# Trainium2, 8 cores: two units of the DeltaNet inversion alternate over two slots, the scans follow one slot later, and the unread matmuls are left out

### Which function is being tuned?

```python
def gated_delta_chunked(q, k, v, g, beta, s0):
    ...
    decay = jnp.exp(jnp.where(incl, gc[..., :, None] - gc[..., None, :], -jnp.inf))
    kb = kc * bc[..., None]
    lower = jnp.where(strict, jnp.einsum('bnhik,bnhjk->bnhij', kb, kc) * decay, 0.0)
    a_mat = lower + jnp.eye(CHUNK, dtype=lower.dtype)
    rhs = jnp.concatenate([vc * bc[..., None], kb * jnp.exp(gc)[..., None]], axis=-1)
    sol = lax.linalg.triangular_solve(a_mat, rhs, left_side=True, lower=True, unit_diagonal=True)
    u, w = sol[..., :dv], sol[..., dv:]
    attn = jnp.einsum('bnhik,bnhjk->bnhij', qc, kc) * decay
    ...
    def step(s, xs):
        qg_i, kd_i, u_i, w_i, attn_i, gl_i = xs
        v_new = u_i - jnp.einsum('bhck,bhkv->bhcv', w_i, s)
        o = jnp.einsum('bhck,bhkv->bhcv', qg_i, s) + jnp.einsum('bhij,bhjv->bhiv', attn_i, v_new)
        s = s * jnp.exp(gl_i)[..., None, None] + jnp.einsum('bhck,bhcv->bhkv', kd_i, v_new)
        return s, o
```

### What does the change do?

- The inversion of a unit takes two slots. In slot `n`, unit `n - 1` does steps 1 to 4 at `u` = 0, 2, 4, 6 and unit `n - 2` does steps 5 to 7 at `u` = 1, 3, 5. Steps 1 to 4 keep banks `i` and `j` and the buffers `CQP[0]`, `CHR[0]`; steps 5 to 7 use bank `k` for the square and for U, bank `j` for the product and W, and `CQP[1]`, `CHR[1]`. Semaphores `ib_*` and `jb_*` count the second half.
- The scan of a unit moves from slot `n - 2` to `n - 3`, in group B too; `KD`, `QG`, `KBG` and `VB` are made a slot later than before, `ATT` gets a fourth buffer, the key products move from `u` = 1 to 3 and their copy from 2 to 4, GpSimd's products from 3 to 5. The outputs' norm and transposes follow a slot later.
- The unread matmuls in `pe_fill` are left out.

```diff
     if 1 <= it <= 8:
-        g += [(3, 1, 'f2', ('ea', it - 1, 0)), (3, 5, 'f2', ('ea', it - 1, 1))]
+        g += [(4, 3, 'f2', ('ea', it - 1, 0)), (4, 5, 'f2', ('ea', it - 1, 1))]
...
     def pe_fill(e, n, u):
 
         it, s = n // 8, n % 8
-
-        if 0 <= it <= 6 and s >= 4 and (s, u) != (7, 7):
-            if (s, u) == (4, 0):
-                e.wait_ge(sem('f0_fr'), FPOS[('m', it, 0)])
-            for kc in range(4):
-                e.matmul(PS['f0'][:, 128:512], IDB[:], hT[:, kc, 0:384], start=True, stop=True)
...
     def pe_mix(e):
...
-                m, ci = n - 2, u // 4
+                m, ci = n - 3, u // 4
                 if 0 <= m < NA and u % 4 == 0:
                     c = 2 * m + ci
                     if ci == 0:
-                        e.wait_ge(sem('j_ev'), 6 * m + 6)
+                        e.wait_ge(sem('jb_ev'), 3 * m + 3)
...
-                m, k = n - 1, u + 1
-                if 0 <= m < NA and k <= 6:
+                m, k = n - 1, u // 2 + 1
+                if 0 <= m < NA and u % 2 == 0:
                     p = m % 2
                     if k == 1:
                         e.wait_ge(sem('mlr'), m + 1)
                         if m >= 1:
-                            e.wait_ge(sem('i_ev'), 6 * m)
+                            e.wait_ge(sem('i_ev'), 4 * m)
                         P, Q = MLR[p][:, 0], MLR[p][:, 1]
                     else:
-                        e.wait_ge(sem('i_ev'), 6 * m + k - 1)
-                        P, Q = CQP[(k - 1) % 2][:, 1], CQP[(k - 1) % 2][:, 0]
-                    R = MLR[p][:, 2] if k == 2 else CHR[(k - 1) % 2][:]
+                        e.wait_ge(sem('i_ev'), 4 * m + k - 1)
+                        P, Q = CQP[0][:, 1], CQP[0][:, 0]
...
                     if k >= 2:
-                        if k > 2 or m >= 1:
-                            e.wait_ge(sem('j_ev'), 6 * m + k - 2)
+                        R = MLR[p][:, 2] if k == 2 else CHR[0][:]
+                        if m >= 1:
+                            e.wait_ge(sem('jb_ev'), 3 * (m - 1) + k - 1)
+                        if k >= 3:
+                            e.wait_ge(sem('j_ev'), 3 * m + k - 2)
                         for d in range(2):
                             ins = e.matmul(PS['j'][:, d * 128:d * 128 + 128], Q[:, d, :].bitcast(F32R), R[:, d, :].bitcast(F32R),
                                            start=True, stop=True)
                         ins.then_inc(sem('j_mm'), 1)
-                if 0 <= m < NA and k == 7:
...
+                m, k = n - 2, u // 2 + 5
+                if 0 <= m < NA and u in (1, 3, 5):
                     p = m % 2
+                    if k == 5:
+                        e.wait_ge(sem('i_ev'), 4 * m + 4)
+                        e.wait_ge(sem('kq_sb'), min(n, NA))
+                        if m >= 1:
+                            e.wait_ge(sem('ib_ev'), 2 * m)
+                        for d in range(2):
+                            ins = e.matmul(PS['k'][:, d * 128:d * 128 + 128], CQP[1][:, 1, d, :].bitcast(F32R), CQP[1][:, 0, d, :].bitcast(F32R),
+                                           start=True, stop=True)
+                        ins.then_inc(sem('ib_mm'), 1)
+                        e.wait_ge(sem('j_ev'), 3 * m + 3)
+                    else:
+                        e.wait_ge(sem('ib_ev'), 2 * m + 1)
+                        e.wait_ge(sem('jb_ev'), 3 * m + k - 5)
+                        if m + 1 < NA:
+                            e.wait_ge(sem('j_ev'), 3 * (m + 1) + k - 5)
+                    if k <= 6:
+                        for d in range(2):
+                            ins = e.matmul(PS['j'][:, d * 128:d * 128 + 128], CQP[1][:, 0, d, :].bitcast(F32R), CHR[1][:, d, :].bitcast(F32R),
+                                           start=True, stop=True)
+                        ins.then_inc(sem('jb_mm'), 1)
+                    else:
+                        e.wait_ge(sem('kbv'), m + 1)
+                        e.wait_ge(sem('kq_sb'), min(n + 1, NA))
...
-                if 0 <= n < NA and u == 1:
+                if 0 <= n < NA and u == 3:
                     h, ts = n // 8, tiles(n)
                     if n >= 1:
                         e.wait_ge(sem('kq_sb'), n)
+                    if n >= 2:
+                        e.wait_ge(sem('ib_ev'), 2 * (n - 2) + 1)
...
     def act_mix(e):
...
-                m, k = n - 1, u + 1
-                if 0 <= m < NA and k <= 5:
-                    w = 2 if k <= 4 else 1
-                    e.activation(CQP[k % 2][:, 0:w].rearrange("p a d n -> p (a d n)").bitcast(F32R), PS['i'][:, 0:256 * w], AF.Copy
-                                 )._wait_ge(sem('i_mm'), 6 * m + k).then_inc(sem('i_ev'), 1)
...
+                m, k = n - 1, u // 2 + 1
+                if 0 <= m < NA and u % 2 == 0:
+                    if 2 <= k <= 3:
+                        e.wait_ge(sem('j_mm'), 3 * m + k - 1)
+                    e.activation(CQP[k // 4][:].rearrange("p a d n -> p (a d n)").bitcast(F32R), PS['i'][:], AF.Copy
+                                 )._wait_ge(sem('i_mm'), 4 * m + k).then_inc(sem('i_ev'), 1)
...
-                    if u == 2:
+                    if u == 4:
                         if n >= 1:
                             e.wait_ge(sem('mlr'), n)
...
     def dve_mix(e):
...
-                m, k = n - 1, u + 1
-                if 0 <= m < NA and k <= 6:
...
+                ps = PS['j'][:, 0:256].rearrange("p (d n) -> p d n", d=2)
+                m, k = n - 1, u // 2 + 1
+                if 0 <= m < NA and u in (2, 4, 6):
+                    R = MLR[m % 2][:, 2] if k == 2 else CHR[0][:]
+                    e.tensor_tensor(CHR[k // 4][:].bitcast(F32R), R, ps, ALU.add
+                                    )._wait_ge(sem('j_mm'), 3 * m + k - 1).then_inc(sem('j_ev'), 1)
+                m, k = n - 2, u // 2 + 5
+                if 0 <= m < NA and u in (1, 3):
+                    dst = CHR[1][:].bitcast(F32R) if k == 5 else TTB[:]
+                    e.tensor_tensor(dst, CHR[1][:], ps, ALU.add)._wait_ge(sem('jb_mm'), 3 * m + k - 4).then_inc(sem('jb_ev'), 1)
```

More of the change, by code:

```diff
@@ L94, in fill_of @@
     if 1 <= it <= 8:
-        g += [(3, 1, 'f2', ('ea', it - 1, 0)), (3, 5, 'f2', ('ea', it - 1, 1))]
+        g += [(4, 3, 'f2', ('ea', it - 1, 0)), (4, 5, 'f2', ('ea', it - 1, 1))]
     if it >= 9:
-        g += [(3, 1 + 2 * j, 'f2', ('eb', it - 9, j)) for j in range(4)]
+        g += [(4, 1 + 2 * j, 'f2', ('eb', it - 9, j)) for j in range(4)]
     return sorted(g, key=lambda x: x[0:2])
@@ L327, in build @@
     WT = [sbs("wt%d" % i, [128, 2, 128], BF16) for i in range(2)]
-    ATT = [sbs("att%d" % i, [128, 2, 128], BF16) for i in range(3)]
+    ATT = [sbs("att%d" % i, [128, 2, 128], BF16) for i in range(4)]
     QG = [sbs("qg%d" % i, [128, 2, 128], BF16) for i in range(3)]
@@ L757, in pool_mix @@
                     e.tensor_tensor(sqb(h)[:, 0:NO], Y3[1][:, NE:NT], Y3[1][:, NE:NT], ALU.mult).then_inc(sem('sq'), 1)
-                if 0 <= n < NA and u == 3:
+                if 0 <= n < NA and u == 5:
                     p = n % 2
                     if n >= 2:
-                        e.wait_ge(sem('j_ev'), 6 * (n - 2) + 1)
+                        e.wait_ge(sem('j_ev'), 3 * (n - 2) + 1)
                     e.wait_ge(sem('kq_sb'), n + 1)
@@ L768, in pool_mix @@
                                     )._wait_ge(sem('m'), n + 1).then_inc(sem('mlr'), 1)
[L769 to L774, removed]
+                m = n - 1
+                if 0 <= m < NA and u == 3:
+                    hh, ts = m // 8, tiles(m)
+                    if m >= 3:
+                        e.wait_ge(sem('kv0'), 2 * (m - 2))
+                        e.wait_ge(sem('kv1'), 2 * (m - 2))
+                    e.wait_ge(sem('geb'), m + 1)
                     e.wait_ge(sem('qn'), hh + 1)
-                    for d in lanes_out(n):
-                        ins = e.tensor_tensor(QG[n % 3][:, d, :], QN[hh % 2][:, own(ts[d])], GE[n % 2][:, d, 3, :], ALU.mult)
+                    for d in lanes_out(m):
+                        ins = e.tensor_tensor(QG[m % 3][:, d, :], QN[hh % 2][:, own(ts[d])], GE[m % 2][:, d, 3, :], ALU.mult)
                     ins.then_inc(sem('qg'), 1)
@@ L907, in pe_mix @@
                         e.wait_ge(sem('ak'), m + 1)
+                        e.wait_ge(sem('kd'), m + 1)
                     for d in range(2):
@@ L913, in pe_mix @@
                             e.matmul(PSD[d][:, 128:256], QG[m % 3][:, d, :], SAb[d][:], start=True, stop=False)
-                            e.matmul(PSD[d][:, 128:256], ATT[m % 3][po, d, :], VN[d][po, :], start=False, stop=True)
+                            e.matmul(PSD[d][:, 128:256], ATT[m % 4][po, d, :], VN[d][po, :], start=False, stop=True)
                         e.matmul(PSD[d][:, 256:384], KD[m % 3][po, d, :], VN[d][po, :], start=True, stop=True
@@ new lines, in pe_mix @@
+                    if k <= 6:
+                        for d in range(2):
```

(81 more changed lines are left out.)

39 lines of the change are left out of this document (17 added, 22 removed).

### What does the profiler show before the change?

The page is one execution under the profiler, slowest core; times in us unless marked ns, Lnnn a source line. Parts: engine busy times, 40 slices in busy tenths (PEclk is TensorE's granted clock), DMA queues, the critical chain, the costliest instruction groups (busy, mean ns, idle before and its releaser), DMA issues.

```text
span 2369.8 us, 41738 instructions; the slowest of 8 cores (2353.2 to 2369.8 us)
## 1 busy us (share of the span) xinstructions
PE 1965.3 (83%) x13528; PEld 1202.1 (51%) x13528; DVE 1158.6 (49%) x3089; ACT 872.5 (37%) x2078; POOL 394.3 (17%) x632
## 2 busy tenths in 40 slices
PE   2236888888888888989898885787899999999993
PEld 0123665656565656566654441243466656566662
DVE  1415667676767676666557678454321111211016
ACT  1114756565656565665524343224311000111000
POOL 0111322222232323232200000011011100101000
PEclk7557999999999999999898895798999999999997
DMA  8983443535352526353452340597477666665662
GB/s 238 150 139 54 64 89 60 96 56 95 56 97 52 98 54 96 58 89 59 82 97 50 55 72 18 117 188 131 81 122 126 99 102 104 99 104 101 98 98 107
DMA packets 109534, 222.21 MB, mean 94 GB/s; under 512 B 9584, under 2 KB 62064, under 8 KB 109328
## 3 DMA queue, kind: packets, MB, share of 16 engines
q0 software_dynamic: 46224, 167.99, 43.6%
q1 hardware_dynamic: 63104, 51.55, 9.1%
HBM read 372.61 MB, written 14.86 MB: 164 GB/s over the span
## 4 chain that ended last, share of the span: by engine, by line
PE 64%; DVE 14%; issue 9%; DMA 7%; ACT 5%; DVEq 1%; POOL 0%; another core or an unknown queue 0%; ACTq 0%; SPq 0%; POOLq 0%
PE ps_f L1610 19%; PE ps_s L1610 12%; PE ps_f L808 11%; PE ps_i L952 4%; DMA wb<-w_ada 4%; PE ps_f L792 3%; PE ps_i L956 2%; PE ps_j L964 2%; DMA x<-xT 2%; DMA wb<-w_out 2%; PE ps_s L914 1%; PE ps_s L913 1%; DVE oo L1297 1%; DVE cn L1326 1%; PE ps_s L915 1%
## 5 line engine op out<-in xcount | busy, mean ns | idle before, releaser
L808 PE MATMUL ps_f<-hT,wb 128*128 128x512 bf16 (+1 forms) x2240 | 466.2, 352 | 2.2 <-DMA wb<-w_in 2.2
L1610 PE MATMUL ps_f<-yT,wb 128*128 128x256 bf16 (+1 forms) x1536 | 262.9, 330 | 19.4 <-ACT yT L1660 11.4
L1023 ACT ACTIVATE cqp<-ps_i 128x512 fp32r<-128x512 f32 (+1 forms) x320 | 176.0, 550 | 273.2 <-PE ps_i L956 265.8
L808 PEld LDWEIGHTS ps_f<-hT,wb 128*128 128x128 bf16 x2240 | 206.4, 101 | 135.6 <-issue 28.8
L1610 PEld LDWEIGHTS ps_f<-yT,wb 128*128 128x128 bf16 x1536 | 151.0, 99 | 126.4 <-issue 33.5
L1610 PE MATMUL ps_f<-rtb,wb 128*128 128x512 bf16 (+1 forms) x1248 | 209.9, 327 | 0.0
L1728 DVE TENSOR_TENSOR rtb<-rl 128x512 bf16<-128x512 f32 (+1 forms) x128 | 66.5, 556 | 275.3 <-ACT rl L1686 275.3
L1610 PE MATMUL ps_s<-yT,wb 128*128 128x512 bf16 (+1 forms) x1024 | 179.9, 334 | 8.1 <-DMA wb<-w_out 8.1
L792 PE MATMUL ps_f<-hT,identb 128*128 128x384 bf16 x868 | 183.2, 335 | 0.0
L1568 POOL DMA_DIRECT2D wb<-w x136 | 71.8, 528 | 626.0 <-PE ps_f L1610 372.6
L1610 PEld LDWEIGHTS ps_f<-rtb,wb 128*128 128x128 bf16 x1248 | 122.1, 98 | 83.2
(11 more groups left out here) (302 smaller groups left out, 3407.2 us busy)
## 6 DMA issues: line engine op xcount, KB each, us to landing
wb<-w POOLq DMA_DIRECT2D x136, 512.0 KB, 5.2
wb<-w_ada POOLq DMA_DIRECT2D x96, 512.0 KB, 8.2
wb<-w_in POOLq DMA_DIRECT2D x56, 512.0 KB, 7.8
bc<-scr_fm SPq DMA_DIRECT2D x128, 128.0 KB, 6.5
wb<-w_out POOLq DMA_DIRECT2D x32, 512.0 KB, 12.2
x<-xT SPq DMA_DIRECT2D x4, 2560.0 KB, 40.4
st_Cn<-stgb SPq DMA_DIRECT2D x32, 128.5 KB, 3.2
st_delta<-stg SPq DMA_DIRECT2D x64, 64.0 KB, 2.0
```

The source lines that it names most:

```text
L808: ins = e.matmul(PS[bank][:, 0:w], wb(i)[:, kc, :], hT[:, kc, c0:c1], start=kc == 0, stop=kc == 15)
L1023: e.activation(CQP[k % 2][:, 0:w].rearrange("p a d n -> p (a d n)").bitcast(F32R), PS['i'][:, 0:256 * w], AF.Copy)._wait_ge(sem('i_mm'), 6 ...
L1610: ins = e.matmul(PS[BK[j]][:, 0:HLEN[p]], wb(i)[:, kc, :], rhs, start=first and kc == 0, stop=last and kc == 15)
```

### How long did it take before?

| | |
|---|---|
| time, median of 3 runs | 2372.21 us (2370.62 to 2516.37) |
| profiled execution | 2371.38 us, span of the core shown 2369.8 us |
| spans of the 8 cores | 2353.2 to 2369.8 us, mean granted clock 0.900 to 0.910 |
| TensorE busy | 1965.3 us (83%) |
| VectorE busy | 1158.6 us (49%) |
| ScalarE busy | 872.5 us (37%) |
| GpSimd busy | 394.3 us (17%) |
| line 792, the unread matmuls | 868 matmuls |

### What was predicted before the run?

It took the bound to be TensorE's work plus its stops for ScalarE's or VectorE's copies. 60 (thin slots) + 20 (other slots) - 28 (clock) - 5 (later scans) = 47 us gained, so 2325 us, range 2250 to 2400.

### Faster or slower?

The edit cost 2.2% of the run time.

The changed kernel takes 2423.98 us (2421.86 to 2425.66, 4 runs) against 2372.53 us for the kernel before in the same series: a ratio of 1.0219, 95% interval 1.0199 to 1.0239. It is slower by 2.2%, and its time lies above the stated range. In some executions of any kernel one die or both run at a lower clock and take some 150 us longer (here one of the kernel before, 2516.37 us); the ratios, and the times of the experiments, leave those out.

The account below looks back on a forecast made before the run.

Parts of the forecast that it names:

- A third of the thin time falls to 1.2 GHz, 1 us per slot back.: Thin slots: 7.6 us of TensorE work grow by 2.5, partly hidden by VectorE; 1 us times 28 taken back.
- strongest objection: Thin slots without unread matmuls: mostly 1.2 GHz, real work doubles to 15.2 us plus stops, slot 17 us, end near 2410 us.
- the 0.14 that the prediction gave to "slower": Whole kernel: chances 0.48 faster by over 2%, 0.38 within 2%, 0.14 slower.
- The sign it had: Profile before: a stretch with TensorE busy 72 of 120 us ran at a granted 0.63, the thin slots at 1.00.
- TensorE keeps 7.6 us of real work per thin slot, which doubles to 15.2 us.: Thin slots: some 7.6 us of real work remain without unread matmuls; the objection doubles them at 1.2 GHz.
- The copies hide behind the other unit, and VectorE's 10.3 us sets 12.5 to 13 us per thin slot, 60 us gained.: 28 thin slots: alternating units hides ScalarE's 0.59 us copy; VectorE becomes the limit; 2.2 us each, about 60 us.
- the 5 us counted as removable: Thin slots: unread matmuls make about 5 us per slot, on the path yet partly covering the copies.
- The 36 other slots give 0.6 us each, 20 us.: The A heads' 36 other slots: TensorE idles up to 1.7 us, of which 0.6 is taken, 20 us.
- The scans a slot later add about 5 us at the end.: End of the A heads' slots: later scans add a short slot, about 5 us.
- 32 us of net gain forecast: Thin slots: about 60 us gained, less 28 us taken back for the clock.

### Why was the prediction wrong?

**The main cause.** Without the unread matmuls TensorE's granted clock falls to 1.2 GHz in the thin slots, the half of each round that has no projection work. Over all cores these slots ran at 1.2 GHz for 0.93 of their time after and 0.05 before, and four of them took 64.9 us instead of 59.2 us; seven rounds of that are 40 us of the 50 us by which the mean span grew. Taken out of the kernel before alone, with its order kept, the unread matmuls raised the time by 1.88%, to 2416 us; put back into the changed kernel they brought it from 2424 to 2401 us. Put back at a third of their width, at the same places and with the same waits, they did not hold the clock (0.88 of the thin time at 1.2 GHz), and the time was 2447 us. What TensorE did before the clock fell was short work with short stops: in a round of thin slots of the changed kernel it was busy 48.3 of 65.4 us and no stop was longer than 2.3 us, yet whole slots stood at a granted 0.50. The Trainium skill, in "TensorE: Matmul & The Clock Gate", section "A second HAM failure mode: psum-queue depth-cycling", describes a kernel whose clock swings because TensorE idles briefly and often between groups of matmuls. The trace agrees as far as short stops go, none of them over 2.3 us in that round; but here the clock stood low through whole thin slots and rose again in the thick ones.

**The second cause is the new order.** With the unread matmuls kept, the order alone costs 1.23% (2401 against 2373 us), although TensorE's waits for the copies of squares and products (19 us in 600 us before) are gone. Mending two positions in the engines' programs took that cost away. U, the inverse applied to the values, was moved into the bank of the key products, so TensorE waits in nearly every slot for ScalarE's copy of them, which stood behind the copy of the third square: U's stops were 30.3 us in 600 us, and with the copy moved ahead 16.9 us, at a ratio of 1.0080. VectorE's attention product had come to stand just ahead of the state update for which the next slot's scan waits: with it moved behind as well, the ratio was 1.0002. The waits are not all of it, for part of the order's cost is again the clock: with the unread matmuls kept, the last thin slot of a round stood at 1.2 GHz for 0.38 of its time in the new order and 0.03 in the old, and for 0.05 with both positions mended. The two causes do not add up: the order costs 29 us of 2373 while the unread matmuls hold the clock for most of the thin time, but only about 7 us (1.0219 less 1.0188, whose intervals overlap) once the thin slots run at 1.2 GHz, where the alternation even gives 1 us per thin round back (65.9 to 64.9 us).

**The steps of the prediction, one by one.**

- *"A third of the thin time falls to 1.2 GHz, 1 us per slot back."* This is the main step that failed. It was 0.93 of the thin time. The prediction had its own strongest objection in hand: thin slots mostly at the low clock, 17 us each, 2410 us in the end. Measured were 16.2 us a slot and 2424 us, so that case named the mechanism; its 17 us came near by two errors that offset each other, 15.2 us of work where 12.1 were measured and 1.8 us of stops where 4.3 were. It deserved more than the 0.14 that the prediction gave to "slower". The sign it had was rough: the stretch with TensorE busy 72 of 120 us at a granted 0.63 is a mean over two parts, one at the full clock and one at the low clock, with the fall at about 1422 us. Two pieces of it:

```profile
1400.00:1420.00 20.00, 15.06 (x89) 7.61 (x86) 15.13 (x53) 10.53 (x20) 1.00 (x2) 0.76 0.44 67
1440.00:1460.00 20.00, 9.23 (x33) 3.75 (x32) 16.43 (x46) 6.75 (x24) 0.00 (x0) 0.50 0.05 14
```

  So the page showed that thin work loses the clock, but not at which share, and nothing in it spoke for a third.
- *"TensorE keeps 7.6 us of real work per thin slot, which doubles to 15.2 us."* The first half holds: before, 51.7 us busy per four slots less 31 groups of 0.66 us leave 7.8 us each, an estimate. It did not double. At 1.2 GHz the slots were busy 12.1 us each (48.3 us for four), a factor of about 1.55. Per four slots that is 17 us more of work, and 9.5 us more of stops (7.6 to 17.1 us), against the 20.5 us of unread matmuls that went: 6 us longer (59.3 to 65.4 us).
- *"The copies hide behind the other unit, and VectorE's 10.3 us sets 12.5 to 13 us per thin slot, 60 us gained."* This is the second step that failed. The copies of squares and products did hide, but TensorE had waited for them only 19 us in 600 us, about 0.5 us a slot, and waits elsewhere grew by more: TensorE's stops in that stretch were 66.6 us before and 71.1 us in the new order with the unread matmuls kept. The 12.5 to 13 us were not reached by any kernel. With the unread matmuls, nearly the full clock (0.02 of the thin time at 1.2 GHz) and both positions mended a thin slot took 14.2 us (56.6 us for four) against 14.8 before; unmended, with 0.10 at 1.2 GHz, 15.2 us. In the one thin slot that kept the full clock with less unread work, the limit was not TensorE's work but the stops at hand-overs: with the unread matmuls a third narrower, it had 1.1 us less of TensorE work, 1.0 us more of stops, and took 15.3 us instead of 15.4. So at least this third of the 5 us counted as removable stood in time that the steps would have waited anyway; for the rest it is not shown.
- *"The 36 other slots give 0.6 us each, 20 us."* They gave nothing: 62.1 to 62.4 us per four thick slots, and the last eight slots of group A, which have no unread matmuls in either kernel, went from 118.4 to 122.3 us.
- *"The scans a slot later add about 5 us at the end."* Right: 1178.6 to 1183.7 us from the last unit of A to the end, and every kernel with the later scans shows it, while the old order without unread matmuls shows 1179.5 us. The first slots gave 4 us of it back, which the prediction did not count: three of them, two with a scan before and one after, went from 42.2 to 37.8 us.

The time came out 99 us above the forecast. The thin slots make about 72 us of that (32 us of net gain forecast, 40 us of loss measured), the 36 other slots about 26 us (20 us forecast, 6 us lost). How the 72 us divide between the clock and the gain that was never there is not shown.

**What stays open.** Moving the attention product gained 18 us. In the four thin slots TensorE's busy time fell by 1.8 us and its stops by 0.6 us, so most of the gain is faster matmuls; but why a product moved by one step lets the last thin slot keep the clock (0.30 to 0.05 of it at 1.2 GHz) was not tested. And no kernel held the full clock in all thin slots with less unread work, so what a thin slot takes at 2.4 GHz without it was not measured.

### What carries over to other kernels?

Before matmuls that nothing reads are taken out or narrowed, look in the same profile for a stretch in which TensorE works as thinly as it then would, and read its granted clock in short windows: here a mean of 0.63 over 120 us hid 80 us at 0.50, the changed slots ran at 0.54, and a third of the unread width cost more (2447 us) than none (2424 us). When work is reordered to hide a hand-over, look at what each engine's program now has just ahead of the instruction that others wait for, and at which banks got a second user: two such positions cost 1.2% here. With both mended the new order was worth nothing (1.0002): the thin slots gained 18 us, and the thick slots, the last slots and the end lost as much. So ask first what the stops that it hides are worth; here they were about 0.5 us of a 15 us slot.

### What did the runs show of the hardware that was not expected?

- The clock stayed low through stretches in which TensorE looked well used: with the narrow unread matmuls it was busy 58.9 of 68.9 us at a granted 0.56, while at the full width 54.5 of 62.4 us stood at 0.92. Busy time is counted in slower matmuls once the clock is down, so a high busy share in a profile does not show that the clock could rise.
- Half the clock is far from half the speed for small matmuls: the same real work in the old order took about 31 us per four thin slots mostly at 2.4 GHz (51.7 us less an estimated 20.5 us of unread matmuls) and 48.5 us mostly at 1.2 GHz.
